# A decoder layer on eight cores: the weighted sum of v and the second tile's output projection each one slot later

## The diff under test

The weighted sum of a block stands nine slots behind the block's first scores, not eight. In the slot where it stood, the first half of the scores of block n+2 stands ahead of it (if the tile has such a block); in the new one the second half does. The output projection of the second tile of each pair and the norm behind it stand one slot later. All other steps keep their slots.

```
-        for lag, step in ((3, ("X", n)), (3, ("N", n)), (6, ("T", n)), (6, ("gm", n)), (7, ("M", n)), (8, ("PV", n)),
+        for lag, step in ((3, ("X", n)), (3, ("N", n)), (6, ("T", n)), (6, ("gm", n)), (7, ("M", n)), (9, ("PV", n)),
                           (10, ("sq", ("y", n), 0)), (10, ("sq", ("y", n), 1)), (11, ("st", ("y", n), 0)),
                           (11, ("rs", ("y", n))), (12, ("ap", ("y", n)))):
             slots[base + 4 * i + lag].append(step)
...
     e = b + 7 + 25
-    slots[e] += [("wo", t1, dm) for dm in range(4)]
-    slots[e + 1] += [("wo", t1, dm) for dm in range(4, 8)]
-    for key, c in ((("n2", t0), 62 if p == 1 else 60), (("n2", t1), e + 2)):
+    slots[e + 1] += [("wo", t1, dm) for dm in range(4)]
+    slots[e + 2] += [("wo", t1, dm) for dm in range(4, 8)]
+    for key, c in ((("n2", t0), 62 if p == 1 else 60), (("n2", t1), e + 3)):
         slots[c] += [("sq", key, 0)]
```

## The program it belongs to

```
x = x + 0.5 * swiglu(rmsnorm(x), ffn1)             # d_model 1024, d_ff 2816
h = rmsnorm(x)
q, k, v, zg = split(h @ w_in + b_in)               # 8 q heads, 2 kv heads, width 64
y_attn = sliding_window_sink_attention(q, k, v)    # blocks of 128, window 128
y_gmlp = chunked_spatial_gating(gelu(zg))          # chunks of 128
y = concat(rmsnorm(y_attn), rmsnorm(y_gmlp))
x = x + y @ w_out + b_out
x = x + 0.5 * swiglu(rmsnorm(x), ffn2)
return rmsnorm(x)
```

## The kernel as it stood

| | |
|---|---|
| time, median of 3 runs | 1277.22 us (1275.63 to 1278.85) |
| the profiled execution's own time | 1275.7 us |
| its span, slowest of 8 cores | 1273.9 us (the cores: 1264.2 to 1273.9) |
| TensorE (PE) busy | 1190.1 us, 93% |
| VectorE (DVE) busy | 525.4 us, 41% |
| ScalarE (ACT) busy | 409.2 us, 32% |
| GpSimd (POOL) busy | 196.8 us, 15% |
| DMA | 111.54 MB, mean 88 GB/s |
| granted TensorE clock, mean of the slowest core | 0.987 |

### One profiled run, no edit

One profiled execution on the slowest core, in us unless ns is written; L12 is line 12 of the kernel. 1 busy time (PEld: TensorE's weight loads), 2 busy tenths in 40 slices (PEclk: granted clock), 3 DMA queues, 4 the chain that ended last, 5 costly groups with the idle time before them and its releaser, 6 DMA issues.

```text
span 1273.9 us, 17609 instructions; the slowest of 8 cores (1264.2 to 1273.9 us)
## 1 busy us (share of the span) xinstructions
PE 1190.1 (93%) x6316; PEld 586.7 (46%) x6408; DVE 525.4 (41%) x907; ACT 409.2 (32%) x553; POOL 196.8 (15%) x226
## 2 busy tenths in 40 slices
PE   2899999999999979999899999899998999999996
PEld 0456656655444434444444444344443444444445
DVE  3512332234336634366643366343655421241145
ACT  2411001122345521455323455215554122202213
POOL 2001000000011331113400113301243000000000
PEclk9999999999999989999999999899998999999998
DMA  7067933443455326553354553266434344464453
GB/s 179 22 115 155 177 51 67 73 71 57 74 87 102 60 43 107 94 98 56 69 99 83 93 89 69 40 116 110 74 58 83 58 74 74 85 134 71 73 129 133
DMA packets 37123, 111.54 MB, mean 88 GB/s; under 512 B 4016, under 2 KB 10672, under 8 KB 37040
## 3 DMA queue, kind: packets, MB, share of 16 engines
q0 software_dynamic: 24080, 92.65, 42.2%
q1 hardware_dynamic: 11728, 17.21, 4.3%
q10 hardware_dynamic: 1232, 0.56, 0.2%
HBM read 194.65 MB, written 8.39 MB: 159 GB/s over the span
## 4 chain that ended last, share of the span: by engine, by line
PE 82%; DVE 6%; ACT 4%; issue 3%; DMA 2%; POOL 1%; ACTq 0%; DVEq 0%; POOLq 0%
PE psf L608 23%; PE psf L584 22%; PE psf L588 22%; PE psm L780 4%; PE psm L691 2%; PE psm L714 2%; PE psm L634 2%; PE psm L703 1%; DVE h_sb L947 1%; DMA yr_sb<-xT 1%; DMA wm_sb<-win 1%; DVE x_sb L947 1%; ACT L839 1%; ACT L849 1%; PE ps_s L728 1%
## 5 line engine op out<-in xcount | busy, mean ns | idle before, releaser
L584 PE MATMUL psf<-h_sb,wf_sb 128*128 128x512 bf16 (+1 forms) x1559 | 346.3, 362 | 12.0 <-DVE h_sb L947 8.5
L588 PE MATMUL psf<-h_sb,wf_sb 128*128 128x512 bf16 (+1 forms) x1558 | 344.8, 363 | 1.5
L608 PE MATMUL psf<-a_sb,wf_sb 128*128 128x512 bf16 (+2 forms) x1585 | 316.3, 356 | 2.8 <-DVE x_sb L977 1.2
L968 DVE TENSOR_TENSOR a_sb<-silu_sb,psf 128x512 bf16<-128x512 bf16 (+1 forms) x198 | 127.2, 643 | 413.2 <-PE psf L588 343.6
L849 ACT ACTIVATE silu_sb<-psf 128x512 bf16<-128x512 f32 (+1 forms) x198 | 110.9, 561 | 384.0 <-PE psf L584 382.4
L584 PEld LDWEIGHTS psf<-h_sb,wf_sb 128*128 128x128 bf16 x1584 | 151.5, 98 | 169.3 <-issue 22.3
L588 PEld LDWEIGHTS psf<-h_sb,wf_sb 128*128 128x128 bf16 x1584 | 155.5, 98 | 160.4 <-issue 2.8
L608 PEld LDWEIGHTS psf<-a_sb,wf_sb 128*128 128x128 bf16 x1606 | 156.6, 99 | 151.8 <-issue 11.4
L977 DVE SCALAR_TENSOR_TENSOR x_sb<-psf,x_sb 128x512 f32<-128x512 f32 (+1 forms) x152 | 91.0, 604 | 164.2 <-PE psf L608 164.2
L476 POOL DMA_DIRECT2D wf_sb<-wup x88 | 47.5, 540 | 551.7 <-PE psf L588 373.2
L849 ACT ACT_TABLE_LOAD x39 | 50.0, 1283 | 116.1 <-PE psf L584 115.8
(11 more groups left out here) (88 smaller groups left out, 745.0 us busy)
## 6 DMA issues: line engine op xcount, KB each, us to landing
wf_sb<-wup POOLq DMA_DIRECT2D x88, 512.0 KB, 5.4
wf_sb<-wdn POOLq DMA_DIRECT2D x31, 704.0 KB, 6.2
wm_sb<-win POOLq DMA_DIRECT2D x28, 512.0 KB, 6.9
wm_sb<-wout POOLq DMA_DIRECT2D x16, 512.0 KB, 5.3
outT<-x_sb SPq DMA_DIRECT2D x24, 256.0 KB, 5.0
x_sb<-xT SPq DMA_DIRECT2D x2, 2048.0 KB, 17.8
x_sb<-xT SPq DMA_DIRECT2D x2, 1536.0 KB, 7.5
outT<-x_sb SPq DMA_DIRECT2D x16, 128.0 KB, 2.0
```

Source lines behind the costliest of these rows:

```text
L584: m = pe.h.matmul(pg[:, 0:n], w[:, 0, d, :], h_sb[:, d, c0:c0 + n], start=d == 0, stop=d == 7)
L588: m = pe.h.matmul(pu[:, 0:n], w[:, 1, d, :], h_sb[:, d, c0:c0 + n], start=d == 0, stop=d == 7)
L608: m = pe.h.matmul(po[:, 0:n], w[:, l, k * 128:(k + 1) * 128], a_sb[:, l, c0:c0 + n], start=l == 0, stop=l == 10)
L968: dve.h.tensor_tensor(a_sb[:, lf % 11, c0:c0 + n], silu_sb[:, g % 2, 0:n], BANK["up", g][:, 0:n], ALU.mult).then_inc(d_a, 1)
```

## Expected

TensorE, busy 93% of the span, was taken to bound the kernel; -5.1 - 5.5 + 2.2 = -8.4 us from 1277.2 us, less a little for other cores, gave 1270 us, range 1265 to 1275.

## Measured

Change in run time: -0.6%.

The changed kernel takes 1269.56 us (median) against 1277.22 us before: a ratio of 0.994, 95% interval 0.9924 to 0.9957, so 7.7 us faster, by the interval 5.5 to 9.7 us. Executions in which the cores of a die were disturbed are left out of all ratios and averages over cores, and of the times given for the experiments, beside which the kernel before, timed again, took 1277.0 us.

What follows compares the result with a forecast made beforehand.

Steps and rivals of the forecast that it cites:

- a little for the other cores: Taken off the summed gain because another core may end last; no size given, forecast 1270 us.
- The weighted sums' wait: Last block of each pair's first tile: a down-projection group fills the wait for masked probabilities at both places, about -5.1 us.
- The projection of the second tiles: Output projection one slot later, behind a down-projection group: 2.54 us off second pair's wait, about 3.0 us off first's, -5.5 us.
- the wait for a bank: First pair's second tile: projection's 1.45 us wait; with the 1.57 us heads wait, about 3.0 us off together.
- The scores' longer wait: Weighted sum no longer fills 0.56 us between score halves; four of eight score waits grow, +2.2 us.
- The strongest way to a slower kernel: VectorE's ordered masks and evictions make later steps wait for the saving; eight score pairs lose 0.56 us: about 1282 us; slower 0.04.

## Afterwards

### Why the prediction was right

It forecast 1270 us, faster, and 1269.56 us was measured. The cause it gave is the measured one: TensorE works through a fixed weave of steps, and a step that comes one slot later lets a feed-forward group run in the time in which it waited. TensorE's waits for the weighted sums fell from 10.3 to 5.8 us and those of the output projection for its normalised heads from 6.0 to 2.0 us; 2.9 us of this came back as longer waits of the scores and for a bank of the projection.

That the time was hit so closely is in part luck. The sum, -8.4 us, had two terms too large and nothing for the clock, and from its 1268.8 us the forecast went up to 1270 us by a little for the other cores that was not worked out.

- *The weighted sums' wait, forecast to fall by 5.1 us (two down groups of 2.54 us), fell by 4.5 us*, from 10.3 to 5.8 us on the same core. A down group's 2.54 us is its busy time, which overlaps with its neighbours; from its start to that of the next step it takes 2.39 us (444.60 to 446.99 us in the changed kernel), 4.8 us for two. The last 0.3 us stays open. With the weighted sum alone moved, the kernel was 3.1 us faster; with the one that waits moved by a second slot, the wait fell by another 4.4 us and the time by 7.4 us. So what a slot brings is one group's time, as long as there is a wait to fill.
- *The projection of the second tiles, forecast at -5.5 us, gave -3.4 us of waits.* Its wait for the normalised heads fell from 6.0 to 2.0 us, as forecast in size (1.57 us gone, 3.60 us to 1.23 us). The mis-sized step is the wait for a bank, which was to go with it: it stayed at 1.41 us, and a second one of 0.78 us came up, so the two rose together from 1.6 to 2.2 us. By the timeline, VectorE frees the bank when it comes to the projection's first evictions, which stand in its order behind the multiplications of the first tile's norm and the evictions of the down groups. They start 10.8 us behind the first of these multiplications in the changed kernel and 10.2 us before, since the group that now runs ahead of the projection has its own eviction ahead of them, so the projection's second step waits as long as it did. VectorE is late there: four of the multiplications take 6.47 us beside the work of GpSimd and 2.73 us after it. With the projection and its norm alone moved the kernel took 1271.9 us.
- *The scores' longer wait, forecast at +2.2 us, is +2.3 us* (12.1 to 14.4 us): four of the eight waits grew, by 0.56 us each. With the weighted sums of the first two blocks of each tile put back between the two halves of the scores it is 12.1 us again.
- *The strongest way to a slower kernel, that VectorE merely hands the saved time on to later steps, did not come about.* Of the waits of the four kinds only the scores' and the bank's grew, by 2.3 and 0.6 us.
- *The clock was missing from the sum.* Over the five stretches beside the moved steps (415 to 440, 440 to 475, 730 to 760, 790 to 815 and 970 to 995 us), the share not granted, times the length and averaged over eight cores, is 7.0 us before and 4.8 us after. It returns behind the weighted sums' shortened waits and is lost again in part behind the scores' longer ones. Over the whole span less comes back: the same measure, averaged over the eight cores in all executions and not the profiled ones alone, is 13.4 us before and 12.3 us after. With the weighted sum two slots later the clock never fell between 440 and 475 us, and averaged over the cores that kernel gained 5.9 us on the changed one, more than the 4.4 us that its wait fell by.

Waits: -4.5 - 4.0 + 0.6 + 2.3 = -5.6 us, and 0.4 us less in the mixer's norm sums (1.7 to 1.3 us); with the 1.1 us of the clock over the whole span this makes -7.1 us, against 7.0 us by which the span of an average core fell and 7.7 us for the time, which goes by the slowest core. The sum leaves out the waits for weights from DMA, which differ by 1 to 2 us from core to core and in the profiled execution of the changed kernel are about 1 us longer on average. The part of the clock is read from the records and was not isolated by a run of its own.

### What to carry to other kernels

In a woven queue, move the step that waits behind a piece of work that is ready, and leave alone its siblings that do not wait: the weighted sum filled a wait at other places, and moving it there too added 2.3 us of waits of the scores. Count the start-to-start time of the work that goes in between, not its busy time, and follow the engine that releases the wait, to see whether a second wait stands right behind it. A wait on TensorE can cost more than its length (here one of 2.44 us did), so look at the granted clock behind it.

### What the runs showed of the hardware that was not expected

The weighted sum waits because its masks start late and are slow just there, and GpSimd has a part in both. A step of VectorE ahead of the masks (L1065, of the gating) waits 3.67 us until GpSimd has normalised an earlier block, whose buffer it writes again; then the two masks take 5.56 us. The kernel before shows the same, with 3.67 and 5.55 us. Two masks of VectorE and the work of GpSimd beside them, kernel after (timeline: start us, us, instructions, idle before and its releaser):

```profile
439.65 1.28 DVE L1054 TENSOR_TENSOR pc_sb<-pc_sb,tri_sb 128x1024 bf16<-128x1024 bf16 x2
...
451.62 1.13 DVE L1065 SCALAR_TENSOR_TENSOR yr_sb<-psm,cvec_sb,bp_sb 128x128 f32<-128x128 f32 x4 [3.67 <-POOL hm_sb L505]
...
454.06 5.56 DVE L1054 TENSOR_TENSOR pc_sb<-pc_sb,tri_sb 128x1024 bf16<-128x1024 bf16 x2
...
454.40 1.91 POOL L501 TENSOR_TENSOR yr_sb<-yr_sb,cvec_sb 128x1024 f32<-128x1024 f32 x1
456.45 2.62 POOL L505 TENSOR_TENSOR hm_sb<-yr_sb,rs_sb 128x1024 bf16<-128x1024 f32 x1
...
624.24 6.47 DVE L947 SCALAR_TENSOR_TENSOR h_sb<-x_sb,cvec_sb,rs_sb 128x512 bf16<-128x512 f32 x4
...
631.23 2.73 DVE L947 SCALAR_TENSOR_TENSOR h_sb<-x_sb,cvec_sb,rs_sb 128x512 bf16<-128x512 f32 x4
...
635.08 1.39 DVE L1076 SCALAR_TENSOR_TENSOR x_sb<-psm,cvec_sb,x_sb 128x512 f32<-128x512 f32 x2
```

The same pair of masks takes 1.28 us with GpSimd idle and 5.56 us while GpSimd normalises the block before. The rows of L947 show the same of the norm's multiplications, the first four of them beside GpSimd; L1076 is the projection's first evictions, behind them. No run here moved the GpSimd work away, so this is read from the trace and not shown by an experiment. The Trainium skill, page "SBUF — State Buffer", section "Who interferes with whom", states that a VectorE instruction with two SBUF inputs contends with a GpSimd instruction that reads SBUF, and calls that contention an exclusive lock. The masks have two SBUF inputs, and the pair ends, at 459.62 us, 0.55 us behind GpSimd's second instruction (459.07 us), which agrees with it.

The clock fell to 1.2 GHz behind a single wait of 2.44 us, that of the scores (kernel after, TensorE):

```profile
430.75 0.61 PE L728 MATMUL ps_s<-kT_sb,q_sb 64*128 64x256 bf16 x4 [2.44 <-DVE p_sb L1038]
431.29 1.07 PE L755 MATMUL psm<-pc_sb,v_sb 128*64 128x512 bf16 x4
432.29 3.37 PE L608 MATMUL psf<-a_sb,wf_sb 128*128 128x512 bf16 x11
...
436.38 2.55 PE L608 MATMUL psf<-a_sb,wf_sb 128*128 128x512 bf16 x11
```

The four matmuls of the weighted sum take 1.07 us where 0.62 us is usual, and the down group 3.37 us where it takes 2.55 us. In the kernel before, the wait at this place was 1.88 us, and one core of eight lost clock there; now seven do. The experiments repeat this: where the wait was 1.89 us, one core (two blocks' weighted sums put back) and two (the projection alone moved) lost clock there, and where it was 2.44 us, eight (the weighted sum alone moved) and seven (the one that waits two slots later) did.
